# The last block's attention in 32 half-head units, with quarters of projections between their steps

## The diff under test

The 16 heads become 32 units, one per head and tile of 128 queries. A unit has its own semaphore counts for scores, exp, transposes, products and scaling; a unit's probabilities leave PSUM through ScalarE (first tile) or VectorE (second tile). Around each unit the list now has: its four transposes, one quarter of an `xbc` projection (four matmul instructions of 512 columns) or half a `z` projection, the scores of the next unit, another such piece, and the products of the unit before. The copy of a projection out of PSUM, the convolution taps and the transposes behind it become list steps of their own, one or more pieces later. The norms and ropes are no longer ahead of all attention but stand one at a time behind the products of the first 13 units, and share PSUM bank 7 with the transposes; the norm's square root and VectorE reciprocal become a logarithm and an exponential on ScalarE. `xw` has two buffers. Behind the 32 units stand the last two pieces and the last product.

```diff
@@ -205,17 +205,38 @@
 
     name, i, w = ROT_LIST[g]
     return (s.pairs_v, 12 * l + 2 * i + w + 1) if name == "pair" else (s.lowc, 6 * l + 2 * i + w + 1)
-GRID = [("grid_norm", i) for i in range(5)] + [("rope", j) for j in range(10)] + [("b_score", 0)]
-for _h in range(16):
-    GRID += ([("b_score", _h + 1)] if _h < 15 else []) + [("b_flip", _h), ("b_apply", _h)] + ([("b_join", _h // 2)] if _h % 2 else [])
-SSM = []
+ROPES = [8, 0, 1, 2, 3, 9, 4, 5, 6, 7]
+EXTRA = {0: ("rope", 1), 1: ("grid_norm", 0), 2: ("rope", 2), 3: ("grid_norm", 1), 4: ("rope", 3), 5: ("grid_norm", 2), 6: ("rope", 9),
+         7: ("grid_norm", 3), 8: ("rope", 4), 9: ("grid_norm", 4), 10: ("rope", 5), 11: ("rope", 6), 12: ("rope", 7)}
+UNITS = 32
+FILL = [[("dt", 2)], [("dt", 3)]]
+FILL += [[("xbc", j, q)] for j in range(12) for q in range(4)] + [[("z", i, q)] for i in range(8) for q in range(2)]
 for _j in range(12):
-    SSM += [("xbc", _j), ("turn", _j)]
-SSM += [("z", 0), ("dt",), ("z", 1), ("softplus",), ("z", 2), ("cumsum",), ("z", 3), ("xbc_silu",), ("z", 4), ("ctx_state", 0),
-        ("z", 5), ("ctx_state", 1), ("z", 6), ("z", 7)]
-BOTH_ORDER = spread(GRID, SSM)
-PROJ_USES = {"xbc": 1, "z": 1, "dt": 1, "cumsum": 1, "ctx_state": 2}
-PROJ_LIST = [(step, k) for step in BOTH_ORDER for k in range(PROJ_USES.get(step[0], 0))]
+    FILL[4 * _j + 6].append(("pad", _j))
+    FILL[4 * _j + 7].append(("taps3", _j))
+    FILL[4 * _j + 9].append(("turn", _j))
+FILL[2].append(("dt_end",))
+FILL[4].append(("softplus",))
+FILL[8].append(("cumsum",))
+FILL[9].append(("cum_end",))
+FILL[55].append(("silu", 0))
+FILL[56] += [("xw", 0), ("xw", 1)]
+FILL[57] += [("ctx", 0), ("ctx", 1), ("h0", 0), ("silu", 1)]
+FILL[60] += [("xw", 2), ("xw", 3)]
+FILL[61] += [("ctx", 2), ("ctx", 3), ("h0", 1)]
+BOTH_ORDER = [("rope", 8), ("dt", 0), ("rope", 0), ("dt", 1), ("b_score", 0)]
+_left = list(FILL)
+for _u in range(UNITS):
+    BOTH_ORDER += [("b_flip", _u)] + _left.pop(0) + ([("b_score", _u + 1)] if _u + 1 < UNITS else []) + _left.pop(0)
+    BOTH_ORDER += ([("b_apply", _u - 1)] if _u else []) + ([EXTRA[_u]] if _u in EXTRA else [])
+    BOTH_ORDER += [("b_join", _u // 4 - 1)] if _u and _u % 4 == 1 and _u > 4 else []
+BOTH_ORDER += [step for group in _left[:1] for step in group] + [("b_apply", UNITS - 1)] + [step for group in _left[1:] for step in group] + [("b_join", 7)]
+PROJ_LIST = []
+for _step in BOTH_ORDER:
+    if (_step[0] in ("xbc", "z") and _step[2] == 0) or _step in (("dt", 0), ("cumsum",)):
+        PROJ_LIST.append((_step, 0))
+    elif _step in (("ctx", 0), ("ctx", 2)):
+        PROJ_LIST += [(_step, 0), (_step, 1)]
 PROJ_AT = {use: g for g, use in enumerate(PROJ_LIST)}
 
...
 
...
@@ -954,57 +976,7 @@
...
+        def grid_norm(i):
+            bank = turn_bank(("grid_norm", i))
+            te.wait_ge(s.gsq, i + 1)
+            width = T if i else 2 * T
+            mm(bank[:, 0:width], heads, b.nrm[:, i % 2, 0:width]).then_inc(s.gnm, 1)
+
+        def rope(j):
+            src = b.q8[:, j, :] if j < 8 else b.kr[:, j - 8, 0:T]
+            bank = turn_bank(("rope", j))
+            if j == 9:
+                te.wait_ge(s.gn, 1)
+            elif 4 <= j < 8:
+                te.wait_ge(s.gn, j - 2)
+            mm(bank[:, 0:T], column(b.cs, CS, "rot"), src).then_inc(s.rot, 1)
+
+        def b_score(u):
+            h, ti = divmod(u, 2)
+            br, j, r = h // 8, h // 2, lanes(h)
+            te.wait_ge(s.rope, max(ROPES.index(j), ROPES.index(8 + br)) + 1)
+            if u >= 2:
+                te.wait_ge(s.b_exp, u - 1)
+            if br == 0:
+                mm(ps[ti][:, 0:T], ident, column(b.cs, CS, "window")[:, ti * T:(ti + 1) * T], start=True, stop=False, group=True)
+            mm(ps[ti][:, :], b.q8[r, j, ti * P:(ti + 1) * P], b.kr[r, br, :], start=br == 1, stop=True, group=True).then_inc(s.b_sm, 1)
+
+        def b_flip(u):
+            h, ti = divmod(u, 2)
+            te.wait_ge(s.b_exp, u + 1)
+            if h:
+                te.wait_ge(s.b_pt_v if ti else s.b_pt, h)
+            for kt in range(4):
+                m = te.transpose(ps[2 + ti][:, kt * P:(kt + 1) * P], b.b_prob[:, h % 2, ti, kt * P:(kt + 1) * P], ident)
+            m.then_inc(s.b_flip, 1)
+
+        def b_apply(u):
+            h, ti = divmod(u, 2)
+            te.wait_ge(s.b_pt_v if ti else s.b_pt, h + 1)
+            if u:
+                te.wait_ge(s.b_oc, u)
+            o = h // 8 * P + h % 2 * HD
+            for kt in range(4):
+                m = mm(ps[4][:, ti * HD:(ti + 1) * HD], b.b_prob_t[:, ti, kt * P:(kt + 1) * P], b.vt2[:, kt, o:o + HD], start=kt == 0, stop=kt == 3)
+            m.then_inc(s.b_om, 1)
+
         def b_join(j):
             bank = turn_bank(("b_join", j))
...
+            te.wait_ge(s.b_oc, 4 * j + 4)
             for ti in range(2):
                 m = te.transpose(bank[:, ti * P:(ti + 1) * P], b.b_otok[:, ti, j * P:(j + 1) * P], ident)
...
+        banks = {}
+
+        def xbc(j, q):
             u = unit_of("xbc", DEPTH, j // 2)
...
+            if q == 0:
+                banks["xbc"] = proj("xbc", j, 0)
+                if j % 2 == 0:
...
@@ -1475,31 +1499,35 @@
         def grid_norm(i):
             src, width = (b.q8[:, 3 + i, :], T) if i else (b.kr[:, 1, :], 2 * T)
             buf = b.nrm[:, i % 2, 0:width]
...
             if i >= 2:
                 sc.wait_ge(s.gn, i - 1)
+            sc.wait_ge(s.lpe, 14)
             act(buf, src, ACT.Square).then_inc(s.gsq, 1)
             sc.wait_ge(s.gnm, i + 1)
...
+            act(buf, ps[7][:, 0:width], ACT.Ln, bias=EPS6, scale=1.0 / HD).then_inc(s.grt, 1)
+            sc.wait_ge(s.grt, 2 * i + 1)
+            act(buf, buf, ACT.Exp, scale=-0.5).then_inc(s.grt, 1)
+
+        def b_score(u):
+            h, ti = divmod(u, 2)
             d = h % 2
...
+            neg = b.b_stat[:, d, 2 + ti:3 + ti]
+            sc.wait_ge(s.b_neg, u + 1)
+            if u >= 4:
+                sc.wait_ge(s.b_flip, u - 3)
+                sc.wait_ge(s.b_oc, u - 3)
+            e = act(b.b_prob[:, d, ti, :], ps[ti][:, :], ACT.Exp, bias=neg, scale=HD ** -0.5, accum_out=b.b_stat[:, d, 4 + ti:5 + ti])
             if h < 8:
...
+                e = act(b.b_stat[:, d, 6 + ti:7 + ti], neg, ACT.Exp, bias=column(b.pp, SP2, "sink")[:, h:h + 1])
             e.then_inc(s.b_exp, 1)
 
...
@@ -1982,60 +2012,61 @@
...
+            reduce(mx, ps[ti][:, :], AX.X, ALU.max).then_inc(s.own_v, own.one())
+            settle()
+            if u >= 4:
+                ve.wait_ge(s.b_exp, u - 3)
             if h < 8:
                 ts(neg, mx, -HD ** -0.5, b.nsink[:, h:h + 1], ALU.mult, ALU.min).then_inc(s.b_neg, 1)
             else:
                 ts(neg, mx, -HD ** -0.5, None, ALU.mult).then_inc(s.b_neg, 1)
 
...
```

More of the change, by code:

```diff
@@ L225, in proj_taken @@
     i = args[0] if args else 0
-    return {"xbc": (s.xpad, i + 1), "z": (s.gpe, i + 1), "dt": (s.ssm_v, 1), "cumsum": (s.ssm_v, 4), "ctx_state": (s.h0, 2 * i + k + 1)}[name]
-TURN_LIST = [step for step in BOTH_ORDER if (step[0] == "turn" and step[1] < 10) or step[0] == "b_join"]
+    return {"xbc": (s.xpad, i + 1), "z": (s.gpe, i + 1), "dt": (s.ssm_v, 1), "cumsum": (s.ssm_v, 4), "ctx": (s.h0, i + k + 1)}[name]
+TURN_LIST = [step for step in BOTH_ORDER if (step[0] == "turn" and step[1] < 10) or step[0] in ("b_join", "rope", "grid_norm")]
 TURN_AT = {step: g for g, step in enumerate(TURN_LIST)}
@@ L420, in place @@
     r.put("dtmp", [P, 3, 128])
-    r.put("xw", [P, DM])
+    r.put("xw", [P, 2, DM])
     r.put("acoef", [P, 32])
@@ L954, in last @@
             project(ps[j % 6][:, 0:T], half(u, j % 2), T).then_inc(s.lp, 1)
[L957 to L1007, removed]
+        te.wait_ge(s.lpe, 14)
         def turn_bank(step):
@@ L1026, in proj, with z_proj @@
             return ps[5 + g % 2]
-        def xbc(j):
+        banks = {}
+        def xbc(j, q):
             u = unit_of("xbc", DEPTH, j // 2)
[L1030 to L1036, removed]
+            if q == 0:
+                banks["xbc"] = proj("xbc", j, 0)
+                if j % 2 == 0:
+                    landed(te, s, u)
+            w = half(u, j % 2)
+            for k in (2 * q, 2 * q + 1):
+                m = mm(banks["xbc"][:, :], w[:, k, :], b.hT[:, k, :], start=k == 0, stop=k == KT - 1)
+            if q == 3:
+                m.then_inc(s.xp, 1)
+        def z_proj(i, q):
             u, ti = unit_of("z", DEPTH, i // 2), i % 2
-            bank = proj("z", i)
-            if ti == 0:
-                landed(te, s, u)
+            if q == 0:
+                banks["z"] = proj("z", i, 0)
+                if ti == 0:
+                    landed(te, s, u)
             w = three(b.ring[u % SLOTS][:, :], KT)
-            for k in range(KT):
-                m = mm(bank[:, 0:T], b.hT[:, k, ti * P:(ti + 1) * P], w[:, k, :], start=k == 0, stop=k == KT - 1)
-            m.then_inc(s.gp, 1)
+            for k in range(4 * q, 4 * q + 4):
```

(147 more changed lines are left out.)

22 lines of the change are left out of this document (12 added, 10 removed).

## What the kernel has to compute

```python
def hybrid_layer(x, xc, ...):
    h = modulate(rms_norm(x, norm1), shift1, scale1)
    hc = modulate(rms_norm(xc, norm1), ...)
    u = h @ w_in
    ...
    ya = window_attention(qa, ka, va, kac, vac, a_sink)          # 8 heads, rope on q and k
    qg = apply_rope(rms_norm(lat('c_q'), c_q_norm), cos, sin)
    kg = apply_rope(rms_norm(lat('c_k'), c_k_norm), cos, sin)
    yg = grid_attention(qg, kg, vg, kgc, vgc)                    # 8 heads, no sink
    ...
    xs_c, bm_c, cm_c, dt_c = ssm_inputs(ctxp('b_xbc'), ctxp('b_dt'), ssm_conv_w, ssm_conv_b, ssm_dt_bias)
    ...
    xs, bm, cm, dt = ssm_inputs(lat('b_xbc'), lat('b_dt'), ssm_conv_w, ssm_conv_b, ssm_dt_bias)
    ...
    ys = ssm_output(yf, jnp.flip(yb, 1), xs, lat('b_z'), ssm_d, ssm_norm)

def ssm_inputs(xbc_raw, dt_raw, conv_w, conv_b, dt_bias):
    xbc = jax.nn.silu(dwconv(xbc_raw, conv_w, conv_b))
    ...
    dt = jax.nn.softplus(dt_raw.astype(jnp.float32).reshape(b, L, 2, SSM_HEADS) + dt_bias.astype(jnp.float32))
```

## The kernel as it stood

| | |
|---|---|
| median of three runs | 2431.61 us |
| the profiled execution | 2427.57 us, span 2425.8 us |
| TensorE matmul busy | 2178.9 us (90% of the span) |
| TensorE weight load busy | 1866.0 us (77%) |
| VectorE busy | 1030.8 us (42%) |
| ScalarE busy | 711.2 us (29%) |
| chain that ended last | TensorE 85%, VectorE 7%, ScalarE 4%, issue 2%, DMA 1% |
| attention steps of the last block | exps start between 1651.6 and 1908.3 us |

### One profiled run, no edit

How to read it: one execution, slowest core, us unless ns; L and a number is a source line. 1 busy time by engine, 2 the same in 40 slices (tenths; PEclk the granted TensorE clock), 3 DMA queues, 4 the chain that set the end, 5 groups by cost and what they waited for, 6 DMA issues and landing times.

```text
span 2425.8 us, 31429 instructions
## 1 busy us (share of the span) xinstructions
PE 2178.9 (90%) x13686; PEld 1866.0 (77%) x13686; DVE 1030.8 (42%) x1745; ACT 711.2 (29%) x1166; POOL 0.2 (0%) x4
## 2 busy tenths in 40 slices
PE   6998888889989998889899988878888889788997
PEld 6998777889989996678789953634457567678997
DVE  5553242445546552323265526152222244326665
ACT  4332213333334332232343312011113112304442
POOL 0000000000000000000000000000000000000000
PEclk9999998999999999999999989998777899899999
DMA  7543231134535452221055558210011122134540
GB/s 273 191 174 122 87 104 35 36 144 178 189 139 192 174 191 70 87 87 36 19 208 181 184 185 337 87 51 19 18 35 35 35 69 93 46 156 144 189 178 29
DMA packets 41496, 291.59 MB, mean 120 GB/s; under 512 B 4752, under 2 KB 5904, under 8 KB 6416
## 3 DMA queue, kind: packets, MB, share of 16 engines
q1 hardware_dynamic: 38736, 282.08, 32.2%
q10 hardware_dynamic: 2624, 7.50, 0.8%
HBM read 288.52 MB, written 1.05 MB: 119 GB/s over the span
## 4 chain that ended last, share of the span: by engine, by line
PE 85%; DVE 7%; ACT 4%; issue 2%; DMA 1%; ACTq 0%; DVEq 0%; SPq 0%
PE ps L551 84%; DVE rstd L1640 1%; DMA ring<-in_w_last 1%; DMA pl<-in_p_layers 1%; DVE hT L1644 0%; DVE hT L1646 0%; PE ps L995 0%; DVE hl L1662 0%; DVE hT L1648 0%; ACT b_prob_t L1503 0%; ACT wh L1246 0%; DVE b_stat L2007 0%; DVE hT L1809 0%; DMA ctxT<-in_ctxT 0%; ACT b_prob L1494 0%
## 5 line engine op out<-in xcount | busy, mean ns | idle before, releaser
L551 PE MATMUL ps<-hh,wh 128*128 128x256 f32 x1760 | 506.3, 288 | 25.2 <-DVE hl L1662 24.3
L551 PE MATMUL ps<-hl,wh 128*128 128x256 f32 x1760 | 502.3, 285 | 0.0
L551 PE MATMUL ps<-hh,wl 128*128 128x256 f32 x1760 | 502.2, 285 | 0.0
L551 PE MATMUL ps<-hT,ring 128*128 128x256 f32 (+1 forms) x1376 | 394.7, 445 | 19.6 <-DVE hT L1648 12.7
L551 PEld LDWEIGHTS ps<-hT,ring 128*128 128x128 f32 x1376 | 275.7, 204 | 130.5 <-issue 83.2
L551 PEld LDWEIGHTS ps<-hh,wh 128*128 128x128 f32 x1760 | 341.3, 194 | 30.6 <-issue 26.2
L551 PEld LDWEIGHTS ps<-hl,wh 128*128 128x128 f32 x1760 | 342.4, 195 | 0.0
L551 PEld LDWEIGHTS ps<-hh,wl 128*128 128x128 f32 x1760 | 342.3, 194 | 0.0
L1658 DVE TENSOR_TENSOR wl<-ring,wh 128x1024 fp32r<-128x1024 f32 x220 | 258.9, 1219 | 28.1 <-ACT wh L1246 28.1
L551 PE MATMUL ps<-xh,dh 128*128 128x256 f32 x880 | 249.1, 283 | 0.9 <-DVE xl L1682 0.9
L551 PE MATMUL ps<-xl,dh 128*128 128x256 f32 x880 | 249.0, 283 | 0.0
(11 more groups left out here) (369 smaller groups left out, 2443.8 us busy)
## 6 DMA issues: line engine op xcount, KB each, us to landing
ring<-in_w_layers SPq DMA_DIRECT2D x172, 1024.0 KB, 4.8
ring<-in_w_last SPq DMA_DIRECT2D x97, 1024.0 KB, 4.9
bias<-in_cl ACTq DMA_DIRECT2D x1, 1152.0 KB, 20.9
cs<-in_cs ACTq DMA_DIRECT2D x1, 1088.0 KB, 5.0
xT<-in_xT ACTq DMA_DIRECT2D x1, 1024.0 KB, 10.4
ctxT<-in_ctxT ACTq DMA_DIRECT2D x1, 1024.0 KB, 7.2
out_x<-hT ACTq DMA_DIRECT2D x1, 1024.0 KB, 4.8
pw<-in_p_wide ACTq DMA_DIRECT2D x2, 384.0 KB, 13.0
```

The source lines that it names most:

```text
L551: return te.matmul(out, lhsT, rhs, start=start, stop=stop, skip_group_check=group)
```

## A guess before measuring

TensorE was taken to bound the stage: 226 us of full-clock work takes 243 us at clock 0.93, plus 17 us idle, so 260 instead of 340 us saves 80: 2352 us, range 2324 to 2392.

## Timing with the edit

Faster: a run takes 3.7% less time than it did.

The changed kernel takes 2341.39 us, median of four runs (2339.18 to 2341.83), against 2431.53 us for the kernel before on the same chip: ratio 0.9626, 95% interval 0.9609 to 0.9642, so 90.1 us less. Its profiled span is 2337.4 us (before: 2425.8).

What follows compares the result with a forecast made beforehand.

Steps and rivals of the forecast that it cites:

- Where the change acts: From 1590 to 1930 us TensorE bounds the kernel, busy 285.65 of 340 us, at a clock of 0.89, then 0.77.
- The chain from a unit's scores to its transposes: In each unit, maximum 0.69 us, scaling 0.25, exp 0.68 and about 0.4 for accumulator and sink: near 2.1 us.
- the quarter projection and the products put in front of the transposes: Between a unit's scores and transposes, TensorE gets 1.7 us of projection and half of 2.20 at most: 2.5 to 2.8 us.
- The wait of the products for the copied probabilities: After a head's transposes TensorE idles 2.55 us for the copy; after the change the copy has a whole unit to finish.
- The remaining idle time: In the changed stage, 17 us left for the start, threaded norms, softplus chain and silus before the context states.
- the clock was put at 0.93: TensorE's granted clock in the changed stage: 0.93, giving 243 us of work; near 0.85 the saving is about 55 us.
- the expected leftovers: Sources of the 17 us idle in the changed stage: start, norms threaded between exps, softplus chain, silus before context states.
- The possible table loads: Norms threaded between exps might bring table loads; counted within the 17 us of idle time, with no size of their own.
- The saving: The stage from 1590 to 1930 us takes 260 instead of 340 us, saving 80 us.
- the work at full clock: TensorE's work in the 340 us stage at full clock: 47.38 x 0.89 + 238.27 x 0.77 = 226 us.
- each wait is paid twice: In the stage, each TensorE wait costs once as idle time and once at half clock, 1.2 instead of 2.4 GHz.
- the half clock paid by the projection alone: Behind a head's 2.55 us wait, the projection runs with weight loads 0.86 us apart, where later ones are 0.43 apart.

## Looking back

### Why the prediction was right

The main cause of the result: in the attention stage of the last block, TensorE no longer stands idle for the results of the other engines (57.0 us before, 15.4 after), and its granted clock rises from 0.81 to 0.94, which cuts the busy time of the same 1023 instructions from 302.0 to 252.8 us. Together they are the 90.8 us by which the stage shrank, from 359.0 to 268.2 us. The placing of work brings this about: with only the products put back behind their own transposes, the changed kernel took 2408.8 us and gave up 67 of its 90 us (63 by the ratios to the kernel before).

Point by point:

- Where the change acts: that TensorE bounds this stage, and that idle time and half clock are two separate losses of like size, held: 41.5 and 49.3 us were saved of them.
- The chain from a unit's scores to its transposes (maximum, scaling, exp) was put at 2.1 us and measures 2.0 us; the quarter projection and the products put in front of the transposes, 2.5 to 2.8 us by the forecast, cover it: in the unit followed through the trace the transposes found their data ready. Where the projections were issued whole, in one place, this cover was gone and the kernel took 2388.8 us.
- The wait of the products for the copied probabilities was to vanish, and did: 18.7 us, and the 7.9 us in front of the same products for which the profile names no releaser, became nothing. What the forecast did not see is why the wait was so long: of the 2.55 us in the head that it read, the last 1.6 passed after VectorE's copy was done, because ScalarE did the next head's exps before its own.
- The remaining idle time was put at 17 us and is 15.4; the clock was put at 0.93 and is 0.94. Of the expected leftovers, three are there: 6.0 us for exps (2.0 for the very first, 4.0 behind the softplus chain, which held up VectorE), 5.2 for the threaded norms and 2.6 around the context states. The idle time saved, 41.5 us, compares with 54.4 - 17 = 37.4 by the forecast.
- The possible table loads were real: 15 in the stage, where the kernel before had 3. Each of the five norms now has a load ahead of the logarithm and one ahead of the exponential, 1283 ns each, and twice TensorE waited 2.6 us for that. What waited was no norm but the turning of attention output, which shares PSUM bank 7 with them. The kernel counts the bank as free only after the exponential, though the logarithm was the last to read it: at 1655.18 us, 1.8 us before TensorE went on at 1656.96. The Trainium skill, page "ScalarE activation tables: per-element evaluation and per-set limits", section "What a function is on this engine", puts functions of different sets one load of 1283 ns apart; the trace shows the same 1283 ns for each load.
- The saving was put at 80 us and was 90.1. About 4 us of the difference lie in the idle time, as above, and 7 in the busy time: 285.7 - 243 = 42.7 us were forecast to go, 49.3 went. The term that was off there is the work at full clock, 226 us for a window of 340 us, taken as busy time times mean clock. The mean clock also counts idle microseconds, and those in front of a fall pass at full clock (1740 to 1744 us of the kernel before: busy 1.71 of 4 us, clock 0.99), so the product is too high; that this is all of it was not shown. The same product over the whole stage gives 302.0 x 0.81 = 245 us before and 252.8 x 0.94 = 238 us after, for the same instructions: 7 us of overstatement.
- One step of the mechanism failed: "each wait is paid twice", once as idle time and once at half clock. Filling the wait with useless matmuls in nine heads did give back 22 us of busy time, so the long gaps, or the lack of dense work in them, count. But with the products put back behind their transposes there were 32 waits, and from 1740 to 1840 us, a ninth of the time idle, the clock was 0.98. And with one whole projection between transposes and products the clock fell with no more than 0.47 us of idle time in 32 us, in the middle of 64 matmuls of 32 columns; the kernel before has the same fall in its own unbroken run of them. Nor was the half clock paid by the projection alone, as the forecast read it: behind the gap of 2.55 us that ended at 1742.29 us the clock was 0.50 from 1744 to 1752 us, through products and scores, and the projection began at 1750.54. So in these traces half clock was seen both behind waits of 2 to 3 us among short steps and inside a run of narrow matmuls without a wait; what decides it is not shown. With quarters between the short steps it was 1.00 over the last 137.8 us of the changed stage. That the clock came out near the forecast owes something to luck: the forecast counted on the end of the waits, and the change broke up the runs of short steps as well.

The Trainium skill, page "TensorE: Matmul & The Clock Gate", section "What's actually happening", says that the gate follows how busy the engine has lately been, with full and half rate as its two states. The traces agree on the two levels (1.00 and 0.50 of 2.4 GHz in stretches of a few microseconds); the section "HAM oscillation — how this bites in real kernels" of that page ties the return to the low level to waits, which the filled gaps fit and the fall inside 9.5 us of unbroken 32-column matmuls does not need.

How the gain divides, by runs: the order alone, with whole heads and whole projections, brought the stage down by 42.6 us (2387.3 us for the kernel); splitting each projection in two on top of that, 12.4 us more (2376.4 us). Putting norms and ropes back in front of the attention in the changed kernel cost 20.1 us in the stage (2360.3 us). What lies between, some 16 us, belongs to half-head units, quarters, two buffers for `xw`, `dt` in four pieces and the norm's new functions together, and was not separated. This adds up steps taken from both ends, as if they were independent, which no run shows.

### What to carry to other kernels

When one engine's strict order holds short dependent steps of an attention, cut the independent dense work into pieces about as long as the chain that they hide (here four matmul instructions of 512 columns, 2.0 us in the trace, for a chain of 2.0 us), and put one piece behind every step that another engine must answer. Finer attention steps alone did not pay: half-head units with the projections left whole took 2388.8 us, no better than a mere re-ordering of whole heads (2387.3 us). Look also at what stands ahead of the awaited step on the engine that must answer, and at the point where a shared bank is given free. Look at the granted clock in stretches of a few microseconds beside the idle time: a run of narrow matmuls with no idle time stood at half clock here, as did the stretches behind the long waits.

### What the runs showed of the hardware that was not expected

- With one whole projection between transposes and products, the clock fell to one half in a stretch where TensorE was busy 31.53 of 32 us, during 64 matmuls of 32 columns (9.53 us together), and was 0.50 over the last 12 us of that stretch. In the kernel before, the same 64 matmuls took 12.02 us without a gap, with the clock at 0.50 from 1820 to 1828 us.
- With products right behind their transposes in the changed kernel, and waits of 0.69 or 0.78 us before all but one of them, 11 us of idle time in 100, the clock was 0.98. Where single waits reached 2.80 us, from 1612 to 1742 us, it was 0.83.
- Added useless work made the kernel faster: 26.3 us of useless matmuls in nine of the waits between transposes and products, and a time 0.5 to 0.8% lower.
- The first 26.4 us of the changed stage ran at 0.61, with ropes, `dt` pieces, the first scores and a wait of 2.0 us for the first exp. That is the lowest clock left in the stage; no run was made to raise it.
